# Feed-forward net of a decoder trunk: split activations stored by token tile, and the closing norm inside the second half

**Profiler page.** The page is one execution under the profiler, slowest core; times in us unless marked ns, Lnnn a source line. Parts: engine busy times, 40 slices in busy tenths (PEclk is TensorE's granted clock), DMA queues, the critical chain, the costliest instruction groups (busy, mean ns, idle before and its releaser), DMA issues. The chain is left out here.

```text
span 3796.3 us, 49559 instructions
## 1 busy us (share of the span) xinstructions
PE 3209.6 (85%) x18461; PEld 2632.9 (69%) x18461; DVE 1380.2 (36%) x2385; ACT 984.6 (26%) x1866; POOL 297.1 (8%) x676
## 2 busy tenths in 40 slices
PE   6997655979999969979676888888487999996995
PEld 5886443779999958868574444444277999995884
DVE  3113533534444432241101444434144444443233
ACT  4221112422222223242201333333132222222222
POOL 0000000001000100000000011111300000010000
PEclk9996557989999989989887999999788999998997
DMA  5212323321111054451106999999442111114354
GB/s 190 91 71 79 106 52 130 112 89 68 68 68 68 35 171 148 129 215 76 60 28 207 333 350 351 350 340 370 146 166 92 65 68 68 68 46 159 116 177 166
DMA packets 280653, 540.02 MB, mean 142 GB/s; under 512 B 31602, under 2 KB 158899, under 8 KB 270499
## 3 DMA queue, kind: packets, MB, share of 16 engines
q1 hardware_dynamic: 251714, 453.45, 35.1%
q0 software_dynamic: 23584, 65.45, 4.5%
q10 hardware_dynamic: 5184, 18.88, 1.2%
HBM read 450.84 MB, written 86.85 MB: 142 GB/s over the span
## 5 line engine op out<-in xcount | busy, mean ns | idle before, releaser
L1534 PE MATMUL ps<-a_lo,ffn_up_w_hi 128*128 128x364 f32 (+1 forms) x2112 | 467.7, 330 | 28.5 <-DVE ffn_up_w_lo L1494 28.5
L1534 PE MATMUL ps<-a_hi,ffn_up_w_hi 128*128 128x364 f32 (+1 forms) x2112 | 467.0, 330 | 0.0
L1534 PE MATMUL ps<-a_hi,ffn_up_w_lo 128*128 128x364 f32 (+1 forms) x2112 | 466.7, 329 | 0.0
L1534 PEld LDWEIGHTS ps<-a_lo,ffn_up_w_hi 128*128 128x128 f32 x2112 | 367.6, 188 | 29.3 <-DVE ffn_up_w_lo L1494 29.3
L1699 PE MATMUL ps<-ffn_down_w_hi,ffn_down_y_lo 128*128 128x512 f32 x792 | 313.3, 396 | 73.3 <-DVE ffn_down_w_lo L1674 73.2
L1534 PEld LDWEIGHTS ps<-a_hi,ffn_up_w_hi 128*128 128x128 f32 x2112 | 367.6, 188 | 0.0
L1534 PEld LDWEIGHTS ps<-a_hi,ffn_up_w_lo 128*128 128x128 f32 x2112 | 367.4, 188 | 0.0
L1479 ACT ACTIVATE ffn_up_up<-ps 128x364 f32<-128x364 f32 (+1 forms) x264 | 101.2, 457 | 834.9 <-PE ps L1534 834.9
L1700 PE MATMUL ps<-ffn_down_w_hi,ffn_down_y_hi 128*128 128x512 f32 x792 | 311.7, 394 | 0.0
L1701 PE MATMUL ps<-ffn_down_w_lo,ffn_down_y_hi 128*128 128x512 f32 x792 | 311.3, 393 | 0.0
L1512 DVE TENSOR_SCALAR ffn_up_cp<-ffn_up_up,ffn_up_tp 128x1024 f32<-128x1024 f32 x88 | 71.7, 814 | 577.1 <-ACT ffn_up_us L1481 577.1
(11 more groups left out here) (312 smaller groups left out, 4564.7 us busy)
## 6 DMA issues: line engine op xcount, KB each, us to landing
attend_b_kr<-in_cache_kt SPq DMA_DIRECT2D x256, 384.0 KB, 6.8
attend_b_vr<-in_cache_v SPq DMA_DIRECT2D x256, 384.0 KB, 9.1
ffn_down_yr<-y_t SPq DMA_DIRECT2D x36, 1408.0 KB, 6.7
ffn_up_raw<-in_w_up SPq DMA_DIRECT2D x44, 1024.0 KB, 4.9
y_t<-ffn_up_y POOLq DMA_DIRECT2D x44, 544.0 KB, 3.0
ffn_down_raw<-in_w_down SPq DMA_DIRECT2D x44, 512.0 KB, 6.3
attend_b_fg<-fg SPq DMA_DIRECT2D x32, 384.0 KB
z_a<-project_z POOLq DMA_DIRECT2D x45, 256.0 KB, 2.3
```

The source lines that it names most:

```text
L1534: last = nc.tensor.matmul(g.ps[:, 3 * x + j, 0:cn], w, m[:, k, c0:c0 + cn], start=(k == 0 and n == 0), stop=(k == KD - 1 and n == 2))
```

**Starting point.**

| | us |
|---|---|
| profiled execution, own time | 3797.99 |
| its span | 3796.3 |
| TensorE matmul busy | 3209.6 (85%) |
| VectorE busy | 1380.2 (36%) |
| ScalarE busy | 984.6 (26%) |
| GpSimd busy | 297.1 (8%) |
| granted TensorE clock, mean | 0.906 |
| DMA, mean over the span | 142 GB/s |

**Computes.**

```
h = h + rmsnorm(o, g_mix_post)
u = rmsnorm(h, g_ffn_pre) @ w_up                  # 1024 -> 2 x 2816
c = cb + sum_i cw[i] * shift(u, i)                # causal, width 3
f = (gelu(c[:2816]) * c[2816:]) @ w_down          # 2816 -> 1024
h = h + rmsnorm(f, g_ffn_post)
# after layer 0:  k, v, logf = rmsnorm(h, g_kv) @ w_kv_shared ...   and a = rmsnorm(h, g_mix_pre)
```

**Patch.**

`ffn_up` now pads y to 1152 tokens with zeros that are set once, splits it on ScalarE and VectorE after the product, and stores both parts. Each part has its own array, `y_hi` and `y_lo`, laid out as (tile, partition, k, column), so that one channel block's store has 9 runs of 512 bytes for each partition. The stage `setup` no longer writes zeros for it.

`ffn_down` loads the two parts of a tile straight into its matmul operands, as 128 rows of 11264 bytes each, and has no `split_y`. All 11 weight pieces of a column half are loaded and split in one go: four ahead of the half's first tile (in the second half, ahead of the load for the first half's last tile), seven behind it. ScalarE keeps the results of the first column half in SBUF (`half`) with their sums of squares. In the second column half each tile is normed as soon as its product is made: sum of squares, root, reciprocal, scaling with the gain, the addition to h (loaded as `x`), the store of h, and in layer 0 the norm of h and the store of the normed rows. Both stores are on ScalarE's queue. Nothing is stored on GpSimd's queue. The matrix `f` is gone.

`project` takes the normed rows as `plain` rows: it loads one tile for each tile of tokens and transposes it. The stage `normalise` behind layer 1 is gone.

```diff
-        self.square = g.sb("square", [P, D])
+        self.square = None if plain else g.sb("square", [P, D])
...
 def ffn_up
+    y = g.sb("y", [P, ROWS])
+    y_parts = [g.sb(f"y_{n}", [P, U, ROWS], F32R) for n in ("hi", "lo")]
...
+                    act.wait_ge(y_done, f + 1)
+                    need(act, y_stored[u], 32 * i)
+                    nc.scalar.activation(y_parts[0][:, u], y[:], ACT.Copy).then_inc(y_hi_done, 1)
...
+            nc.vector.memset(y[:, TOK:], 0.0).then_inc(zeroed, 1)
...
-                    need(dve, y_stored[u], 16 * i)
-                    nc.vector.tensor_tensor(y[:, u], cp[:, 0], cp[:, 1], ALU.mult).then_inc(y_done, 1)
+                    need(dve, y_lo_done, f)
+                    nc.vector.tensor_tensor(y[:, 0:TOK], cp[:, 0], cp[:, 1], ALU.mult).then_inc(y_done, 1)
+                    dve.wait_ge(y_hi_done, f + 1)
+                    nc.vector.tensor_tensor(y_parts[1][:, u], y[:], y_parts[0][:, u].bitcast(F32),
+                                            ALU.subtract).then_inc(y_lo_done, 1)
...
-                    pool.wait_ge(y_done, f + 1)
-                    pool.dma_start(at(y_t, f)[:, 0:TOK], y[:, u]).then_inc(y_stored[u].sem, 16)
+                    pool.wait_ge(y_lo_done, f + 1)
+                    for dst, part in zip(y_out, y_parts):
+                        pool.dma_start(at(dst.rearrange("t p k c -> k p t c"), f), part[:, u].bitcast(F32).rearrange(
+                            "p (t c) -> p t c", t=TILES)).then_inc(y_stored[u].sem, 16)
...
 def ffn_down, removed
-            def load_y(x):
-                if x >= 2:
-                    sp.wait_ge(y_lo_done, x - 1)
-                sp.dma_start(yr[:, x % 2], y_t[:, :, items[x][1] * P:items[x][1] * P + P].rearrange(
-                    "k p c -> p k c")).then_inc(y_in[x % 2], 16)
-            def split_y(x):
-                act.wait_ge(y_in[x % 2], 16 * (x // 2 + 1))
-                if x >= 2:
-                    act.wait_ge(*used(x - 2))
-                nc.scalar.activation(y_hi[:, x % 2], yr[:, x % 2], ACT.Copy).then_inc(y_hi_done, 1)
-            def evac(x):
-                act.wait_ge(*used(x))
-                need(act, stored[x % 2], 16 * (x // 2))
-                nc.scalar.activation(z[:, x % 2], g.ps[:, x % 8], ACT.Copy).then_inc(z_out, 1)
...
-                nc.vector.tensor_tensor(y_lo[:, x % 2], yr[:, x % 2], y_hi[:, x % 2].bitcast(F32),
-                                        ALU.subtract).then_inc(y_lo_done, 1)
...
-                pool.dma_start(outs(n, t)[0][0], z[:, x % 2]).then_inc(stored[x % 2].sem, 16)
 def ffn_down, new: SP
+            def load_y(i):
+                if i >= 2:
+                    sp.wait_ge(*used(i - 2))
+                for src, dst in zip(y_in, (y_hi, y_lo)):
+                    sp.dma_start(dst[:, i % 2].bitcast(F32), src[items[i][1]]).then_inc(y_loaded[i % 2], 16)
+            def load_x(t):
+                if t >= 2:
+                    if n_out is not None:
+                        sp.wait_ge(n_done, t - 1)
+                    sp.wait_ge(h_stored[t % 2], 16 * (t // 2))
+                sp.dma_start(xs[:, t % 2], x[t]).then_inc(x_in[t % 2], 16)
+            load_w(0, range(WS))
+            load_y(0)
+            load_w(0, range(WS, W))
+            load_y(1)
+            sp.dma_start(post[:], post_gain.broadcast_to([P, D])).then_inc(post_in, 16)
+            for t in range(2):
+                load_x(t)
+            for i in range(2, len(items)):
+                if i == TILES - 1:
+                    load_w(1, range(WS))
+                load_y(i)
+                if i == TILES:
+                    load_w(1, range(WS, W))
+                if TILES + 2 <= i:
+                    load_x(i - TILES)
 def ffn_down, new: ACT
+            def keep_half(t):
+                act.wait_ge(*used(t))
+                nc.scalar.activation(half[:, t], g.ps[:, t % 8], ACT.Copy).then_inc(half_out, 1)
+                act.wait_ge(half_out, t + 1)
+                need(act, half_sum, t)
+                nc.scalar.activation(square[:, 0:NC], half[:, t], ACT.Square, accum_out=stat[:, t, 0:1]).then_inc(
+                    half_sum, 1)
+            def norm_o(t):
+                act.wait_ge(*used(TILES + t))
+                need(act, o_sum, t)
+                if n_out is not None:
+                    need(act, h_sum, t)
                 if t == 0:
-                    split_w(n, FIRST)
-                if t == 1:
-                    split_w(n, REST)
-                if x > 0:
-                    evac(x - 1)
-            evac(len(items) - 1)
+                    act.wait_ge(half_sum, TILES)
+                nc.scalar.activation(square[:, 0:NC], product(t), ACT.Square, accum_out=stat[:, t, 1:2]).then_inc(
+                    o_sum, 1)
+                act.wait_ge(o_total, t + 1)
+                nc.scalar.activation(stat[:, t, 3:4], stat[:, t, 2:3], ACT.Sqrt, scale=1.0 / D,
+                                     bias=eps[:]).then_inc(o_std, 1)
+            def norm_h(t):
+                act.wait_ge(h_done, t + 1)
+                act.dma_start(h_out[t], xs[:, t % 2]).then_inc(h_stored[t % 2], 16)
+                if n_out is None:
+                    return
+                act.wait_ge(o_sum, t + 1)
+                nc.scalar.activation(square[:], xs[:, t % 2], ACT.Square, accum_out=stat[:, t, 5:6]).then_inc(h_sum, 1)
+                act.wait_ge(h_sum, t + 1)
+                nc.scalar.activation(stat[:, t, 6:7], stat[:, t, 5:6], ACT.Sqrt, scale=1.0 / D,
+                                     bias=eps[:]).then_inc(h_std, 1)
+                act.wait_ge(n_done, t + 1)
+                act.dma_start(n_out[t], ys[:]).then_inc(n_stored[t % 2], 16)
+            act.wait_ge(eps_set, 1)
+            split_w(0)
+            for t in range(TILES):
+                if t == T1:
+                    split_w(1)
+                keep_half(t)
+            for t in range(TILES):
+                norm_o(t)
+                norm_h(t)
...
 def ffn_down, new: DVE
+            def tile(t):
+                dve.wait_ge(o_sum, t + 1)
+                V.tensor_tensor(stat[:, t, 2:3], stat[:, t, 0:1], stat[:, t, 1:2], ALU.add).then_inc(o_total, 1)
+                dve.wait_ge(o_std, t + 1)
+                V.reciprocal(stat[:, t, 4:5], stat[:, t, 3:4]).then_inc(o_rstd, 1)
+                dve.wait_ge(o_rstd, t + 1)
+                if n_out is not None and t > 0:
+                    dve.wait_ge(n_stored[(t - 1) % 2], 16 * ((t - 1) // 2 + 1))
+                elif t > 0:
+                    dve.wait_ge(h_done, t)
+                for n, src in enumerate((half[:, t], product(t))):
+                    V.scalar_tensor_tensor(out=ys[:, n * NC:n * NC + NC], in0=src, scalar=stat[:, t, 4:5],
+                                           in1=post[:, n * NC:n * NC + NC], op0=ALU.mult, op1=ALU.mult).then_inc(
+                                               o_normed, 1)
+                dve.wait_ge(o_normed, 2 * t + 2)
+                dve.wait_ge(x_in[t % 2], 16 * (t // 2) + 16)
+                V.tensor_tensor(xs[:, t % 2], xs[:, t % 2], ys[:], ALU.add).then_inc(h_done, 1)
+                if n_out is None:
+                    return
+                dve.wait_ge(h_std, t + 1)
+                V.reciprocal(stat[:, t, 7:8], stat[:, t, 6:7]).then_inc(h_rstd, 1)
+                dve.wait_ge(h_rstd, t + 1)
+                dve.wait_ge(h_done, t + 1)
+                V.tensor_scalar(ys[:], xs[:, t % 2], stat[:, t, 7:8], None, ALU.mult).then_inc(n_done, 1)
+            split_w(0)
+            split_w(1)
+            dve.wait_ge(half_sum, TILES)
+            dve.wait_ge(post_in, 16)
+            for t in range(TILES):
+                tile(t)
...
 def ffn_down, new: PE
+                pe.wait_ge(y_loaded[i % 2], 32 * (i // 2) + 32)
+                if i >= 8:
+                    if i - 8 < TILES:
+                        pe.wait_ge(half_out, i - 7)
+                    else:
+                        pe.wait_ge(o_normed, 2 * (i - 8 - TILES) + 2)
...
 def build
-                for k in range(KF):
-                    sp.dma_start(y_t[k, :, TOK:], zero[:, 0:ROWS - TOK]).then_inc(zero_out, 16)
-                sp.wait_ge(zero_out, 16 * (KF + 1))
+                sp.wait_ge(zero_out, 16)
...
-            ffn_down(g, y_t, d["w_down"][layer], columns(f, TILES))
-        ffn(0, d["w_out_a"], tiles(d["x"]), h1)
+            ffn_down(g, y_parts, d["w_down"][layer], h_mid, d["g_ffn_post"][layer], h_out, n_out)
+        ffn(0, d["w_out_a"], tiles(d["x"]), h1, h2, tiles(h_n))
...
-                rows=dict(src=h1, gain="one", residual=(tiles(f), d["g_ffn_post"][0]), h_out=h2, slots=4))
+                rows=dict(src=tiles(h_n), plain=True))
...
-        ffn(1, d["w_out_b"], h2, h3)
-        normalise(g, None, h3, residual=(tiles(f), d["g_ffn_post"][1]), h_out=tiles(d["y"]))
+        ffn(1, d["w_out_b"], h2, h3, tiles(d["y"]), None)
```

(4 more changed lines are left out.)

113 lines of the change are left out of this document (48 added, 65 removed).

**Predicted.** TensorE was taken to bound both feed-forward halves, so time could move only at seams and operand waits. Terms -3.5 (setup) + 10.6 - 16 - 4 + 6.9 - 11 - 39.8 = -56.8 from 3792.4 gave 3736 us, range 3719 to 3760.

**After the run.** New time over old: 0.9845, so faster.

The changed kernel takes 3734.28 us (median of four runs, 3731.38 to 3739.03) where the kernel before, run beside it, takes 3790.93 (four runs, 3786.93 to 3805.63). The ratio is 0.9845, with a 95% interval of 0.9816 to 0.9874. The forecast of 3736 is off by 2 us, which is closer than the runs can tell: the interval of the ratio is 22 us wide. The profiled execution has a span of 3734.8 us where that of before had 3796.3: 61.5 less.

The account below looks back on a forecast made before the run.

Parts of the forecast that it names:

- first half, steady: Steps of `ffn_up`: added copy, subtract and stores stay hidden within 24 us: 0.
- its closings, two: End of `ffn_up` in each layer: later and larger y stores cost +5.3 us per layer, +10.6 for two.
- second half, openings, two: Start of `ffn_down`: tile 0 ends at +32.7, 8.0 us earlier, second tile unstalled: -8.0 per layer, -16 for two.
- between the column halves, two: Column change in `ffn_down`: new weight order removes stall for weights queued behind y: -2.0 us per layer, -4 for two.
- second half, steady: Tiles of `ffn_down`: doubled y loads take 10.5 us plus 2 for landing, hidden in 14.96: 0.
- layer 0's closing: End of layer 0's `ffn_down`: last tile's norm, store and seam take 12.8 us instead of 5.9: +6.9.
- projection: Start of `project`: normed rows bring the first product to +9.8 from +19.6, and less waiting follows: -11 us.
- end: Behind layer 1's last result: 7.6 us of norm and store instead of 47.4: -39.8.
- The term of 2.7: In each closing of `ffn_up`: +2.7 us for more y store bytes, called a third of the way between 1.5 and 6.7.
- Late operand loads: Rival in `ffn_down`: at a mean of 250 GB/s layer 0's last eight tiles cost +38 us, 3774; chance 0.10.
- Short-run stores: Rival in `ffn_up`: stores of 512-byte runs bound it from 10.4 ns a run; at 12 ns +158 us, 3894; chance 0.04.
- More than forecast: Rival at closings, column change, setup and projection: larger gains, 3731 or below, to 3722; chance of under 3722 0.06.

Follow-up runs that it names:

- e3_zeros: The changed kernel with the 22 stores of zeros put back into the setup, into an array that nothing reads: 3731.35 us (one run).
- the control: The changed kernel again, unaltered, measured beside two variants on the same chip: 3726.73 us, ratio 0.9837 to the kernel before.
- p3_stores: The changed kernel with each store of split y made three times, the further ones into arrays that nothing reads: 3752.22 us (one run).
- e1: The kernel before with the change's first half and setup, parts loaded as operands, old weight order, norm in later stages: 3806.23 us, ratio 1.0036.
- o1: The kernel before with only the new order of weight loads and of their splits: 3788.5 us, ratio 0.9989.
- e2: As e1, with the change's new order of weights added, norm still in later stages: 3777.0 us, ratio 0.9959 to the kernel before.
- m4_loads: The changed kernel with four unneeded weight pieces more loaded per tile of the second column half, from its third tile on: 3731.91 us (one run).
- m2: The changed kernel with two unneeded weight pieces more loaded per tile of the second column half, from its third tile on: 3733.29 us (one run).
- l1_layout: The changed kernel with the split parts kept in the old layout (stores of 4608-byte rows, loads of 512-byte runs): 3736.51 us, ratio 0.9859.

**Why the prediction was right, and where it was not.**

| step of the sum | predicted | measured | from |
|---|---|---|---|
| setup | -3.5 | -3.7 | 16.87 to 13.21; 3.3 by e3_zeros |
| first half, steady | 0 | 0 | step 24.00 in both |
| its closings, two | +10.6 | +9.9 | 14.54 to 19.52 and 19.49 |
| second half, openings, two | -16 | -15.6 | to tile 1's result, 55.64 and 55.97 before |
| between the column halves, two | -4 | -4.4 | tile 1's result to the last |
| second half, steady | 0 | 0 | 14.96 in both |
| layer 0's closing | +6.9 | +6.3 | 5.87 to 12.20 |
| projection | -11 | -10.4 | -8.5 to the first product, -1.9 behind it |
| end | -39.8 | -40.2 | 47.4 to 7.17 |
| sum | -56.8 | -58.0 | |

The spans differ by 61.5, 3.5 more than the seams. That lies in stages that the change doesn't touch. The largest difference is in the retention stage: from its first load to the next stage's it took 217.9 us before and 214.7 after, but 218.7 in the control of the same changed kernel. It is variation from one execution to the next. The mechanism of the forecast, that time moves only at the seams and by how much at each, is borne out part by part. That the total came within 2 us is in part luck: the measured parts differ from the forecast ones by up to 0.7 us each way and largely cancel, and the medians of equal kernels differ by more than 2 us (3734.28 here, 3726.73 in the control).

*First half.* VectorE's 12.54 and ScalarE's 6.50 us per step are as reckoned (12.2, 6.4), and so are the new links at the end, 1.16 and 1.36 us; the store went out 2.6 us later, as forecast. The rest of the closing, 2.7 in the forecast, is 2.4: the second issue, at 1.00 us, moved the state store by 1.4, and from there to SP's first issue it is 7.75 where it was 6.72. The term of 2.7 is not what its words say. A third of the way from 1.5 to 6.7 is 3.2, which would have made the two closings +11.6. It leaned on a price of 3.5 ns a run that a row only bounded from above; p3_stores bounds it at 2.1.

*Opening.* The sum is right by luck: two errors cancel. Predicted was tile 0's end at +32.7, its result at +33 to +34, and no stall behind it. Measured is +31.65 and +31.54, since the first product came 0.7 us earlier than +15. Then tile 1's step is 16.08 and 16.75 us instead of 14.96. That is the step that failed: "in at about +28.5, no stall". Its load goes out at +20.3 (1364.27 in layer 0, where +19.5 was forecast), behind seven weight pieces whose slots come free late, and the product that needs it starts at +32.4. The reason given for the gain, that the old order and the shared splits cost 9.7 us, was also too simple. Neither removing the splits (e1, where 6.00 of 6.90 us of the wait for weights stayed) nor reordering the weights (o1) gave it; each alone left or made another wait, and only both give 10 us a layer.

*Column change.* Forecast -2.0 per layer, of a stall of 2.8; it is gone entirely, 2.8 in layer 0 and 1.6 in layer 1, where it was smaller. So the -4 for two layers is right because layer 1, taken as layer 0, had less to give. In e1 the stall grew instead; the new order of the weights takes it away (e2).

*Rates.* The forecast rested on 424 GB/s in a window of 2 us. The changed kernel held 437 over 6 us, and m4_loads 413 over 100. The Trainium skill (DMA: Bandwidth & Descriptors, where 436 GB/s comes from) has 358 GB/s bind between HBM and SBUF. The traces of this case, with one core at work, disagree, and they decide.

*Closing, projection, end.* The last tile's norm took 6.98 us from its result to the end of the second scaling (7.5 forecast) and 4.1 us in layer 1 (4.5). The projection was 1.4 us too optimistic: the weights were in at +9.5 (ScalarE starts at 1652.74) and not at +8.2.

*Rivals.* Late operand loads are refuted by m2 and m4: at 346 GB/s no product of the steady part waits, and the steps of m4 leave no room for the 2 us of landing that the forecast added to its 10.5. Short-run stores are refuted by p3. More than forecast was not won.

**What to carry over.**

When loads are doubled and put straight into the operands to save a split, put what the next products need first ahead of them in the queue in the same edit: the split alone made this kernel slower, the order alone did nothing, both together gave 0.4%. A norm over rows that are just being made belongs where they are made: the separate pass at the end was worth 40 of the 57 us. Look for the price of a seam in the timeline, and subtract it stage by stage; a difference of 10 us in a run of 3730 is lost where one untouched stage varies by 18 and another by 10.

**Of the hardware, not expected.**

- With the DMA engines full, loads of mostly 512-byte runs moved 353 GB/s (`l1_layout`), rows of mostly 11264 bytes 437 (the changed kernel), in the same six microseconds of the same stage. The first of two loads of 2816 such runs was issued in 0.37 us, the second, right behind it, held SP for 3.07 in the median, where a load of long rows took 0.43.
- Stores of 512-byte runs through GpSimd's queue: 1.00 us of POOL per 1152 runs (0.53 for 128 rows of 4608 bytes), and at most 2.1 ns a run on the engines when many are queued (`p3_stores`).
- The DMA share is not proportional to the rate: 270 GB/s at 0.76, 346 at 0.92, 413 at 1.00.
- Stages with the same code differ between executions: over the fourteen profiles `attend_b` took 711.6 to 729.8 us and the retention stage 209.1 to 218.7, while the second half of the feed-forward net repeats within 1 us in the two profiles of the changed kernel (287.1 and 286.2, 287.7 and 287.4).
